# Key rotation beside the square sums, transposes one place later, softplus in three parts, and bank reads moved ahead of root, conversion and remainder

### Which function is being tuned?

```python
for i in range(DEPTH):                      # DEPTH = 2, x is 256 tokens x 2048
    h = rmsnorm(x, norm_w[i])
    proj = h @ w_in[i]
    (u, s5_gate, z, xbc, dt_raw, q, k, v, att_gate,
     merge_logits) = jnp.split(proj, pts, axis=-1)
    y_s5 = s5_mixer(...) * silu(s5_gate)    # complex diagonal SSM, GELU, GLU matrix product
    y_ssd = ssd_mixer(...)                  # dt = softplus(dt_raw + dt_bias); a = dt * -exp(a_log); chunked scan
    y_att = window_attention(...)           # q, k = rmsnorm, then partial_rope; sliding window, sinks, * silu(gate)
    ys = jnp.stack([y_s5, y_ssd, y_att], axis=2)
    branches = jnp.einsum('blnw,nwd->blnd', ys, w_branch[i])
    gates = sigmoid(merge_logits).reshape(bsz, L, N_BRANCH, D_MODEL)
    x = x + jnp.sum(gates * branches, axis=2) @ w_out[i]

def rmsnorm(t, w):
    return t * lax.rsqrt(jnp.mean(t * t, axis=-1, keepdims=True) + EPS) * w
```

### Which lines change?

Six places are reordered; the same values are computed.

- Keys: the rotation matrix times the key norm weight (`rotk`) is made once, the rotated raw keys are multiplied by TensorE beside the sum of squares (after tile 8, before: after tile 13), and the inverse norm is multiplied in at the end.
- The step transposes (`dt`) and the power transposes (`lam_T`) go behind tile 7; before, they were behind tiles 6 and 5. ScalarE's copy of the powers and its exponential for dt go to place 8.
- The softplus of dt and the correction step of the key norm are cut into parts at places 10, 11 and 12.
- In the gate tiles, ScalarE reads the second bank (`gate(.., 1)`) ahead of the inverse root of the queries.
- In the GLU tiles, ScalarE's tanh of the bank goes ahead of the conversion of the next weight tile.
- In the branch tiles, VectorE multiplies the first bank (`branch(n, 0)`) ahead of the remainder of the next weight tile.

```diff
@@ -186,6 +186,7 @@
         bgh = sb("bgh", [P, BT])
         csb = sb("csb", [P, 3, 16])
         rotw = sb("rotw", [P, P])
+        rotk = sb("rotk", [P, P])
         work = top[0]
 
         tab = at("tab", [P, 2, TOK], F32, o_proj + SG * TOK * 4)
@@ -776,7 +777,9 @@
                         W.wait(LV, "turn_abs")
                         LA.mark(e.activation(sp[:, 5, :], sp[:, 3, :], ACT.Sin, scale=TWO_PI / 2), "s5_sin")
                         LA.mark(e.activation(sp[:, 6, :], sp[:, 4, :], ACT.Sin, scale=-TWO_PI / 2, bias=C("half_pi")), "s5_cos")
-                    if n == 7:
+                    if n == 8:
+                        W.wait(LP, "lam_T")
+                        LA.mark(e.activation(bw[:, 0, :], b5[:, 0:256], ACT.Copy), "lam_t")
                         W.wait(LV, "dt_abs")
                         LA.mark(e.activation(sd[:, 2, :], sd[:, 1, :], ACT.Exp, scale=-1.0), "dt_exp")
                     if n == 15:
@@ -787,8 +790,6 @@
                         W.wait(LA, "cs_row")
                         e.dma_start(cscr[:], csr[0:16, :]).then_inc(cs_out, 16)
                     if n == 6:
-                        W.wait(LP, "lam_T")
-                        LA.mark(e.activation(bw[:, 0, :], b5[:, 0:256], ACT.Copy), "lam_t")
                         W.wait(LV, "k_raw")
                         LA.mark(e.activation(kk[:, 0, :], kt[:].rearrange("p a b -> p (a b)"), ACT.Square), "k_sq")
                     if 5 <= n < 9:
@@ -892,14 +893,13 @@
                                 att_norm()
                             if s % QUAD == QUAD - 1:
                                 gate(s // QUAD, 0)
-                            if t == 1:
-                                inv_sqrt(MA, "q", qh[:], rq[:], rv[:], lambda: W.wait(MV, "q_v"))
                             if t == 5:
                                 pt_out(0)
                                 pt_out(1)
                             if s % QUAD == QUAD - 1:
                                 gate(s // QUAD, 1)
                             if t == 1:
+                                inv_sqrt(MA, "q", qh[:], rq[:], rv[:], lambda: W.wait(MV, "q_v"))
                                 decay_exp()
                             hi(nb, s + LEAD)
                             if t == 0:
@@ -949,6 +949,15 @@
                 for n in range(12):
                     if n < 8:
                         part(n, nb[0] + (n + 3), nj + n, t5)
+                    else:
+                        j = n - 8
+                        e.wait_ge(pair_done, nb[0] + (n + 3))
+                        if j >= 2:
+                            W.wait(LV, f"glu_y{j - 2}")
+                        for a in range(2):
+                            m = 2 * j + a
+                            LA.mark(e.activation(tg[:, j % 2, a, :], mm[:, n % 2, a * 256:a * 256 + 256], ACT.Tanh, scale=0.25,
+                                                 bias=bgh[:, m:m + 1]), f"glu_t{m}")
                     hi(nb, n + LEAD)
                     if n == 1:
                         LA.mark(e.activation(g2_hi[:], proj[:, 0:BT, :], ACT.Copy), "g2_hi")
@@ -965,14 +974,6 @@
                         ssd_hi(0)
                         ssd_hi(1)
                     if n >= 8:
-                        j = n - 8
-                        e.wait_ge(pair_done, nb[0] + (n + 3))
-                        if j >= 2:
-                            W.wait(LV, f"glu_y{j - 2}")
-                        for a in range(2):
-                            m = 2 * j + a
-                            LA.mark(e.activation(tg[:, j % 2, a, :], mm[:, n % 2, a * 256:a * 256 + 256], ACT.Tanh, scale=0.25,
-                                                 bias=bgh[:, m:m + 1]), f"glu_t{m}")
                         if j < 3:
                             sg_tanh(j + 1)
                         if j == 0:
@@ -1044,11 +1045,19 @@
 
             def newton(S, nm, y, t, v):
 
+                newton_product(S, nm, y, t, v)
+                newton_step(S, nm, y, t)
+
+            def newton_product(S, nm, y, t, v):
+
                 W.wait(S_A[S], nm + "_r")
                 S.mark(tt_(t, y, y, ALU.mult), nm + "_n1")
                 W.wait(S, nm + "_n1")
                 S.mark(tt_(t, t, v, ALU.mult), nm + "_n2")
                 W.wait(S, nm + "_n2")
+
+            def newton_step(S, nm, y, t):
+
                 S.mark(e.tensor_scalar(t, t, -0.5, 1.5, ALU.mult, ALU.add), nm + "_n3")
                 W.wait(S, nm + "_n3")
                 S.mark(tt_(y, y, t, ALU.mult), nm + "_n4")
@@ -1195,16 +1204,23 @@
                 def D(k):
                     return sd[:, k, :]
 
-                def dt_softplus():
+                def dt_ratio():
 
                     W.wait(LA, "dt_exp")
                     chain(e.tensor_scalar(D(3), D(2), 2.0, None, ALU.add))
                     chain(e.reciprocal(D(4), D(3)))
                     chain(tt_(D(3), D(2), D(4), ALU.mult))
                     chain(tt_(D(4), D(3), D(3), ALU.mult))
-                    chain(e.tensor_scalar(D(5), D(4), 1.0 / 17, None, ALU.mult))
-                    for k in (15, 13, 11, 9, 7, 5, 3):
+
+                def dt_series(part):
+
+                    if part == 0:
+                        chain(e.tensor_scalar(D(5), D(4), 1.0 / 17, None, ALU.mult))
+                    for k in ((15, 13, 11, 9), (7, 5, 3))[part]:
                         chain(e.scalar_tensor_tensor(D(5), D(5), 1.0 / k, D(4), ALU.add, ALU.mult))
+
+                def dt_steps():
+
                     chain(e.scalar_tensor_tensor(D(5), D(5), 1.0, D(3), ALU.add, ALU.mult))
                     chain(e.tensor_scalar(D(1), D(0), 0.0, None, ALU.max))
                     chain(e.scalar_tensor_tensor(D(7), D(5), 2.0, D(1), ALU.mult, ALU.add))
@@ -1280,7 +1296,7 @@
                         s5_powers()
                     if n in (8, 9):
                         c_gamma(n - 8)
-                    if n == 6:
+                    if n == 7:
                         W.wait(LP, "dt")
                         for t in range(2):
                             LV.mark(tt_(sd[:, 0, t * 16:t * 16 + 16], b6[:, 256 + t * 16:272 + t * 16], PR("dt_bias", 0, 16), ALU.add),
@@ -1297,14 +1313,18 @@
                         if t >= 2:
                             W.wait(LV, f"bc_silu{t - 2}")
                         conv(bc_dst(t), proj[:, BC + t, :], lambda k, t=t: PR("conv", (8 + t) * 5 + k), LV, f"bc_conv{t}_")
+                    if n == 11:
+                        newton_step(LV, "k", kk[:, 0, :], kk[:, 1, :])
+                        dt_series(0)
                     if n == 12:
-                        dt_softplus()
+                        dt_series(1)
+                        dt_steps()
                     if n == 9:
                         W.wait(LP, "k_ss")
                         LV.mark(e.tensor_scalar(kk[:, 3, :], b7[:], 1.0 / HD, EPS, ALU.mult, ALU.add), "k_v")
                     if n == 10:
-                        newton(LV, "k", kk[:, 0, :], kk[:, 1, :], kk[:, 3, :])
-                        chain(e.scalar_tensor_tensor(kk[:, 1, :], ktf, PR("k_norm"), kk[:, 0, :], ALU.mult, ALU.mult), "kn")
+                        newton_product(LV, "k", kk[:, 0, :], kk[:, 1, :], kk[:, 3, :])
+                        dt_ratio()
                     if n == 13:
 
                         for g in range(2):
@@ -1314,14 +1334,18 @@
                             LV.mark(e.scalar_tensor_tensor(gm[:, g, 0:128], b[:, 0:128], 0.25, tri, ALU.mult, ALU.mult), f"gm{g}0")
                             LV.mark(e.tensor_scalar(gm[:, g, 128:256], b[:, 128:256], 0.25, None, ALU.mult), f"gm{g}1")
                             LV.mark(e.scalar_tensor_tensor(gm[:, g, 256:384], b[:, 256:384], 0.25, tri, ALU.mult, ALU.mult), f"gm{g}2")
+                    if n == 6:
+                        chain(e.tensor_scalar(rotk[:], C("rot"), PR("k_norm"), None, ALU.mult), "rotk")
                     if n == 11:
                         chain(e.tensor_scalar(rotw[:], C("rot"), PR("q_norm"), None, ALU.mult), "rotw")
-                    if n == 14:
-
-                        LV.mark(tt_(two(kk[:, 0, :]), two(kk[:, 1, :]), twice(C("cos")), ALU.mult), "k_c")
+                    if n == 13:
+                        chain(e.scalar_tensor_tensor(two(kk[:, 1, :]), two(ktf), PR("k_norm"), twice(C("cos")), ALU.mult, ALU.mult), "k_c")
                         W.wait(LP, "k_rot")
                         chain(tt_(two(kk[:, 3, :]), two(b6[:]), twice(C("sin")), ALU.mult))
-                        chain(tt_(ktf, kk[:, 0, :], kk[:, 3, :], ALU.add), "k_fin")
+                    if n == 14:
+
+                        chain(tt_(kk[:, 1, :], kk[:, 1, :], kk[:, 3, :], ALU.add))
+                        chain(tt_(ktf, kk[:, 1, :], kk[:, 0, :], ALU.mult), "k_fin")
                         chain(e.tensor_scalar(small[:, 9:10], C("half_pi"), 0.0, None, ALU.mult), "prep_end")
                 e.wait_ge(in_read, e.snap(L * 34 + 2))
                 W.settle()
@@ -1632,8 +1656,8 @@
 
```

(11 more changed lines are left out.)

### Where does the old version spend its time?

How to read it: one execution, slowest core, us unless ns; L and a number is a source line. 1 busy time by engine, 2 the same in 40 slices (tenths; PEclk the granted TensorE clock), 3 DMA queues, 4 the chain that set the end, 5 groups by cost and what they waited for, 6 DMA issues and landing times.

```text
span 1868.0 us, 34909 instructions
## 1 busy us (share of the span) xinstructions
PE 1825.7 (98%) x11720; PEld 1553.7 (83%) x11720; DVE 1376.9 (74%) x1867; ACT 951.4 (51%) x1128; POOL 550.7 (29%) x632
## 2 busy tenths in 40 slices
PE   6999999999999999999999999999999999999998
PEld 6898888877877888888889888887877778888887
DVE  6986666788787777666678766678787876776656
ACT  5334444657666564334354344446666575633434
POOL 5053434172552010002412533442452700000043
PEclk9999999999999999999999999999999999999999
DMA  7465555556455547665654555556465554566655
GB/s 287 149 210 182 196 176 201 192 198 214 166 205 205 177 174 269 227 226 205 213 199 173 191 190 181 202 192 215 160 211 203 199 185 171 201 250 244 227 202 203
DMA packets 80786, 376.97 MB, mean 202 GB/s; under 512 B 20848, under 2 KB 27536, under 8 KB 41872
## 3 DMA queue, kind: packets, MB, share of 16 engines
q1 hardware_dynamic: 76560, 360.00, 54.7%
q0 software_dynamic: 2368, 10.99, 1.6%
q10 hardware_dynamic: 1760, 4.75, 0.6%
HBM read 356.00 MB, written 21.79 MB: 202 GB/s over the span
## 4 chain that ended last, share of the span: by engine, by line
PE 85%; DVE 6%; issue 4%; DMA 3%; ACT 2%; POOL 1%; SPq 0%; DVEq 0%; ACTq 0%; POOLq 0%
PE mm L1711 21%; PE mm L1742 14%; PE mm L1744 13%; PE mm L1743 13%; PE mm L1712 11%; DMA raw<-in_stream 2%; DVE w_lo L1036 1%; PE mm L1695 1%; PE mm L1697 1%; PE mm L1696 1%; PE bs L1864 1%; ACT w_hi L717 1%; PE b L1854 1%; PE bs L1870 1%; PE b L1921 1%
## 5 line engine op out<-in xcount | busy, mean ns | idle before, releaser
L1036 DVE TENSOR_TENSOR w_lo<-raw,w_hi 128x2048 fp32r<-128x2048 f32 x299 | 696.8, 2335 | 238.3 <-ACT w_hi L717 228.8
L717 ACT ACTIVATE w_hi<-raw 128x2048 fp32r<-128x2048 f32 x299 | 569.7, 1912 | 430.4 <-DMA raw<-in_stream 427.3
L1711 PE MATMUL mm<-h_both,w_hi 128*128 128x512 f32 x1792 | 636.7, 400 | 0.3 <-DVE h_both L1630 0.3
L1712 PE MATMUL mm<-h_both,w_lo 128*128 128x256 f32 x1792 | 503.0, 281 | 0.0
L1711 PEld LDWEIGHTS mm<-h_both,w_hi 128*128 128x128 f32 x1792 | 336.7, 188 | 85.1 <-DVE h_both L1630 1.0
L1712 PEld LDWEIGHTS mm<-h_both,w_lo 128*128 128x128 f32 x1792 | 338.5, 189 | 0.1
L1742 PE MATMUL mm<-w_lo,h_both 128*128 128x512 f32 x768 | 306.6, 399 | 2.3 <-ACT gt L854 2.3
L1744 PE MATMUL mm<-w_hi,h_both 128*128 128x512 f32 x768 | 299.5, 390 | 0.0
L1743 PE MATMUL mm<-w_hi,h_both 128*128 128x512 f32 x768 | 299.4, 390 | 0.0
L698 POOL TENSOR_TENSOR ssum<-ssum,proj 128x256 f32<-128x256 f32 x32 | 77.3, 2415 | 380.1 <-ACT proj L1005 353.4
L1742 PEld LDWEIGHTS mm<-w_lo,h_both 128*128 128x128 f32 x768 | 144.1, 188 | 37.4 <-ACT gt L854 6.7
(11 more groups left out here) (337 smaller groups left out, 2593.5 us busy)
## 6 DMA issues: line engine op xcount, KB each, us to landing
raw<-in_stream SPq DMA_DIRECT2D x300, 1024.0 KB, 4.9
gscr<-gt SPq DMA_DIRECT2D x48, 256.0 KB, 6.0
gin<-gscr SPq DMA_DIRECT2D x24, 512.0 KB, 5.7
bd<-in_bdense SPq DMA_DIRECT2D x16, 384.0 KB, 5.2
lam<-lscr SPq DMA_DIRECT2D x128, 32.0 KB, 3.3
crow<-cscr POOLq DMA_DIRECT2D x16, 256.0 KB, 5.1
x_old<-out POOLq DMA_DIRECT2D x2, 2048.0 KB, 11.4
out<-proj ACTq DMA_DIRECT2D x8, 512.0 KB, 5.3
```

What stands on the lines that cost most here:

```text
L717: e.activation(w_hi[:, j % RAW, :], raw[:, j % RAW, :], ACT.Copy).then_inc(hi_done, 1)
L1036: e.tensor_tensor(w_lo[:, j % RAW, :], raw[:, j % RAW, :], w_hi[:, j % RAW, :].bitcast(F32), ALU.subtract).then_inc(lo_done, 1)
L1711: e.matmul(mm[:, j % 2, :], w_hi[:, j % RAW, w], h_both[:, k].rearrange("p a t -> p (a t)"), start=k == 0, stop=False)
L1712: ins = e.matmul(mm[:, j % 2, 256:512], w_lo[:, j % RAW, w], h_hi[:, k, :], start=False, stop=k == KT - 1)
```

### What were the times without the change?

| | |
|---|---|
| median of 3 runs | 1871.02 us (1867.33 to 1872.56) |
| the profiled execution's own time | 1869.73 us |
| its span | 1868.0 us |
| TensorE busy | 1825.7 us (98%) |
| TensorE weight loads | 1553.7 us (83%) |
| VectorE busy | 1376.9 us (74%) |
| ScalarE busy | 951.4 us (51%) |
| GpSimd busy | 550.7 us (29%) |
| DMA | 376.97 MB, mean 202 GB/s |
| chain that ended last | PE 85%; DVE 6%; issue 4%; DMA 3%; ACT 2%; POOL 1% |

### What happened to the run time?

Change in run time: -0.33%.

| | before | changed |
|---|---|---|
| median | 1871.02 us | 1864.01 us |
| range of 5 runs | 1867.33 to 1872.56 | 1863.06 to 1865.05 |
| span of the profiled execution | 1868.0 us | 1863.2 us |
| TensorE busy | 1825.7 us | 1825.0 us |

The changed kernel takes 0.9967 of the time before, 95% interval 0.9956 to 0.9978, which is 4 to 8 us less. 1860 us had been forecast. Of all executions behind this document one, of the kernel with the split alone, took 3648.83 us instead of 1866 to 1868; it is left out of that kernel's ratio.

The account below looks back on a forecast made before the run. TensorE, busy 98% of the span, was taken as the bound, so only its waits could be won: 3.7 + 2.3 + 1 + 5.5 = 12.5 us off 1871.0 gives 1858.5, said as 1860 for returning waits; range 1854 to 1867 us.

Parts of the forecast that it names:

- waits that come back: Whole kernel: waits tend to return in part at the next join, so 1860 us was said instead of 1858.5.
- terms for the bank reads: GLU, gate and branch banks read earlier: 3.7, 2.3 and about 1 us of TensorE's waits should go.
- the one for the preparation: Preparation: moved power transposes and softplus cut in three should win 5.5 of 7.6 us of TensorE's waits.
- case for no gain: VectorE paces the preparation, new waits eat all 7.6 us, GLU and gates win only part: 1867 us; no separate chance.
- GLU: GLU tiles: with tanh ahead of the weight tile's conversion, TensorE's 3.7 us of bank waits should go.
- Branches: Branch tiles: reading the first bank ahead of the remainder should save about 1 us.
- Gates: Gate tiles: second bank no longer waits for logarithm and exponential, so 2.3 us should go.
- new wait for the dt step: Preparation: the new product after tile 8 waits for VectorE's dt step, about 1 us in each layer.
- delay of the bank read ahead of the last one: Preparation: softplus cut in three brings the last read some 3 us earlier but delays the one before; no size given.

Follow-up runs that it names:

- the kernel with the split alone: Changed kernel with power and step transposes and key rotation back in their old places, split and three bank reads kept: 1867.08 us, ratio 0.9987.

### Why the direction was right and the size too large

**The main cause of the gain: banks are read before slower work.** With the preparation of the kernel before and only the three bank reads moved, the kernel took 1862.97 us against 1869.22 us for the kernel before in the same set, 6.3 us less, a ratio of 0.9968 (0.9956 to 0.9980), and the whole change has 0.9967 (0.9956 to 0.9978). The preparation part of the change adds nothing that can be measured. The forecast gave the three bank reads 7.0 us and the preparation 5.5 us, took 1.5 us off the sum of 12.5 for waits that come back, and said 1860 us. So its terms for the bank reads were nearly right in sum, the one for the preparation was wrong, and the measured 1864 us lies in its range of 1854 to 1867 us because that range is wide enough to bear a missing 5.5 us.

The forecast's case for no gain had VectorE set the pace of the preparation, so that new waits eat all that was to be won there, with part of the GLU and gate waits lost too, at 1867 us. Its first half came true and its second did not.

**GLU: right.** The forecast was that 3.7 us of waiting would go once ScalarE's tanh of a finished bank no longer stood behind the wait for the next weight tile. The GLU stages of the profiled executions fell from 24.86 to 22.54 us and from 24.46 to 22.79 us, 4.0 us in all. Of ScalarE's wait of 6.97 us for a tile, only the last 4.9 us had a finished bank lying unread: TensorE's last product for it ended at 702.12 us, and the wait ran to 706.99. What the forecast did not see is that this gain does not last by itself: with the GLU order alone the kernel was 1.8 us faster (ratio 0.9992, 0.9983 to 1.0001), since TensorE came earlier to the branch tiles and waited there 1.4 and 0.9 us in layer 1 for banks that VectorE reads behind a remainder of 2.28 us. With both orders moved it was 4.7 us faster (0.9969, 0.9956 to 0.9981).

**Branches: undersized, and partly returned.** About 1 us was forecast; the branch stages got 2.2 us shorter (134.71 to 133.33 and 134.09 to 133.30), and the output stages 1.0 us longer, since TensorE's wait ahead of the merged activations grew from 0.2 to 0.7 us in each layer. Net 1.1 us, by this pair of executions; in two other kernels with the old branch order layer 1's output stage took 90.3 instead of 91.9 us, for no reason that was found. That wait of 0.7 us is there in every kernel with the new branch order and in none with the old one. VectorE's timeline fits the reason: the product of layer 0's last branch bank started 1.1 us after TensorE's first output product, behind a remainder, instead of 0.3 us after it; no run isolates this, nor the branch order by itself.

**Gates: right in size, for a different sum.** 2.3 us were to go because the bank no longer waits for ScalarE's logarithm and exponential. Alone, that order made the kernel 2.8 us faster (0.9987, 0.9977 to 0.9998), and each gate stage 1.1 us shorter. The eight bank waits of 0.3 us went, but six waits of 0.3 us for the query norm came. It still pays, because four bank waits in a layer cost 0.56 us each, product by product, for a printed 0.29 us (2.2 us), and three query waits cost 0.41 us each for a printed 0.34 us (1.2 us).

**Preparation: wrong, and this is where the forecast is too large.** The change puts the transposes of the powers and of the steps two and one tiles later, multiplies the rotated keys beside their square sums, and cuts the softplus of dt and the correction of the key norm into parts. The forecast counted 5.5 of 7.6 us of waits as won, and the medians show nothing won. The waits of TensorE in the profiled executions from the third tile to the end of the preparation add up to 4.6 us in layer 0 and 3.4 us in layer 1 before, and to 4.6 and 3.5 us after. The forecast named both halves of the cause and didn't follow them to the end: a new wait for the dt step (it came, 1.1 and 0.4 us), and a delay of the bank read ahead of the last one. That delay was taken for small. It was 3.7 us: the read went from 111.81 to 115.48 us, because 3.6 us of the softplus series and 1.9 us of the key norm's correction were put in front of it, on an engine that waited for nothing from 104 to 121 us. The last read came 2.2 us earlier, 120.73 instead of 122.94 us, but TensorE had already been stopped one tile ahead. Two waits in layer 0, 2.3 us for `rtok` (VectorE's copy of the tokens' inverse norms, behind which the power transposes stood) and 1.9 us for the last read, became one of 1.1 and one of 3.1 us. In layer 1 two of 1.5 and 1.6 us became one of 3.1.

**What the split costs depends on where the transposes stand.** These are the ratios to the kernel before, all with the three bank reads moved:

| | softplus and correction in one piece | split |
|---|---|---|
| transposes and key rotation in their old places | 0.9968 | 0.9987 |
| transposes and key rotation in their new places | 0.9961 | 0.9967 (the whole change) |

With the old places the split took the kernel from 1862.97 to 1867.08 us in one set, and the preparation from 114.48 and 105.99 to 118.08 and 108.61 us; 1.12 us of the delay of layer 0's bank read there is a product of keys and norm weight that moved with the correction and that the changed kernel doesn't have. With the new places, the split undone gave 1862.41 us (0.9961, 0.9948 to 0.9975), which can't be told from the whole change, so there the split costs at most little. In one piece, the moved transposes win nothing measurable either (1862.41 against 1862.97 us): the `rtok` wait of 2.3 us goes, and 1.1 us for the dt step and 1.0 us more at the last read come. With the split, the new places are better than the old by 0.0020, about 3.7 us. Whether the softplus or the correction is the dear part of the split was not tried, nor was the key rotation without the transposes.

**The second price of a long wait is the clock.** Behind each of the two waits of 3.1 us in the changed kernel the granted clock fell (to 0.50, TensorE's lower level of 1.2 GHz, from 116 to 122 us), and products that had started 0.12 us apart started 0.21 us apart: 26 of them in layer 0 and 16 in layer 1. From the third tile on, slow products cost 2.7 and 1.7 us after the change and 1.6 and 0.4 us before (each is the excess over 0.12 us, summed). The difference, 2.4 us, accounts for the 2.3 us by which the preparation grew while its waits stayed the same. So in these two executions gathering two waits into one longer wait was a loss although their sum was the same. The medians do not resolve it: the kernel with the split undone has single waits of 2.7 and 2.5 us with slow products behind both and took 1862.41 us, the one with the old preparation has waits of 1.5 to 2.3 us and took 1862.97. The Trainium skill ("TensorE: Matmul & The Clock Gate", Part 1: The HAM clock gate) says that TensorE's clock is passed through a gate at half rate when the engine has been idle and at full rate when it has been busy; the granted 0.50 behind these waits agrees.

### What carries over to other kernels?

An engine's share of work between two bank reads is a budget: before a chain is cut and spread over earlier places, add up what each piece puts ahead of the next read that the matrix engine needs, not only ahead of the one that was late. A read of a finished bank belongs ahead of a conversion or a remainder for a tile that is needed later, and where two stages follow each other in this manner both must be reordered, or part of the first one's gain is paid as a wait in the second, as here 2.2 of 4.3 us. And count waits singly, with the granted clock behind each: in layer 1, where waits of 1.5 and 1.6 us became one of 3.1 us, the slow products behind them rose from 0.4 to 1.7 us in the profiled executions.

### What did the runs show of the hardware?

Whether the clock falls behind a wait of about 2 us is a matter of the execution. Behind the same wait of 2.0 us for the GLU bank in layer 0, the kernel before went on at 0.12 us for a product, and the kernel with the gate order alone went over to 0.21 us (timeline of TensorE in the latter):

```profile
709.94 0.38 PE L1694 MATMUL mm<-g_lo,w_hi 128*128 128x256 f32 x1 [2.04 <-ACT tg L973]
710.16 0.28 PE L1695 MATMUL mm<-g_hi,w_lo 128*128 128x256 f32 x1
710.28 0.28 PE L1696 MATMUL mm<-g_hi,w_hi 128*128 128x256 f32 x1
710.39 0.32 PE L1694 MATMUL mm<-g_lo,w_hi 128*128 128x256 f32 x1
710.51 0.41 PE L1695 MATMUL mm<-g_hi,w_lo 128*128 128x256 f32 x1
710.72 0.41 PE L1696 MATMUL mm<-g_hi,w_hi 128*128 128x256 f32 x1
```

That stage then took 26.36 us instead of 24.86. The 2.3 us wait for `rtok` in layer 0 was followed by 13 to 17 slow products in four kernels and by none in one. A wait of 1.8 and one of 1.9 us were followed by 17 and 15, another of 1.9 us by none. All six waits of 2.5 us and more in the preparations behind the third tile (two each in the changed kernel, in the one with the transposes and rotation back in their old places, and in the one with the split undone) were followed by 15 to 26 slow products. None of the waits of 1.5 to 1.7 us was. The slow stretch at the start of the program had 40, 39, 35 and 10 products in different kernels with the same start. The Trainium skill ("TensorE: Matmul & The Clock Gate", Part 1: The HAM clock gate) says that the number of products at the lower clock varies from run to run for one kernel; the traces agree as far as kernels with the same start show it, since none was traced twice. The stretch at the start cost the span nothing: from the first product to the first one of the third tile it was 18.6 us in all eight traces, since TensorE waited longer there where it had multiplied faster. The later ones cost 1.2 to 1.7 us each, and 2.4 us behind layer 0's wait of 3.1 us in the changed kernel. As an estimate from these, a single profiled span of this kernel is good to some 2 to 3 us only. The lengths of stages without such a stretch say more: the input projection took 196.96 or 196.97 us in both layers of every trace.

Two products of 512 and 256 columns took 0.347 us in layer 1's output stage in two of the eight traces and 0.353 us in the other six, at a granted clock of 1.00 in both cases; over the stage that is 1.6 us, and its cause is open.

A wait of 0.29 us at a bank cost 0.45 us from product to product and another 0.11 us in the step behind it. VectorE's 128x32 operations took 0.18 us each at 42 us and up to 1.29 us at 116 us in the kernel before, where seven of the softplus series took 3.53 us together, in a stretch where GpSimd was busy for 6.97 of 8 us; that GpSimd is the reason was not tried.
